# Where three modulation products are summed: the odd layer's shift beside the key/value blocks, the even scale earlier in the feed-forward

### Which function is being tuned?

```python
def _modulation(cvec, w, b):
    m = jax.nn.silu(cvec) @ w + b          # w: 2048 x 6144
    m = m[..., None, :]
    return m[..., :D_MODEL], m[..., D_MODEL:2 * D_MODEL], m[..., 2 * D_MODEL:]

# even layer: c and c_ctx (two vectors through the same weights)
shift, scale, gate = _modulation(c, mod_w, mod_b)
shift_c, scale_c, gate_c = _modulation(c_ctx, mod_w, mod_b)
h = _rmsnorm(x, pre_g) * (1 + scale) + shift
hc = _rmsnorm(ctx, pre_g) * (1 + scale_c) + shift_c
...
x = x + gate * _rmsnorm(y @ w_out, post_g)

# odd layer: c alone
shift, scale, gate = _modulation(c, mod_w, mod_b)
h = _rmsnorm(x, pre_g) * (1 + scale) + shift
...
x = x + gate * _rmsnorm(y @ w_out, post_g)
```

### What does the change do?

The six units change their order, and with it the place of most of them. The odd layer's shift leaves the feed-forward (32 halves in places 22 to 70) and is now done beside the last query block (4 halves), the first key/value block (14) and the second (14), with its four turning instructions directly behind the last of these. The even shift and scale are spread over places 22 to 120 and 130 to 228 of the feed-forward, and are turned in places 120 to 130 and 228 to 238; the even scale is summed by TensorE behind the third of the last four feed-forward blocks and its bias added at place 250. The odd scale is done with 24 halves beside attention and 8 beside the output product, the odd gate with 2 beside the output product and 30 beside the odd layer's input products.

```diff
-MOD_UNITS = [("ev_gate", 1), ("od_shift", 1), ("ev_shift", 2), ("ev_scale", 2), ("od_scale", 1), ("od_gate", 1)]
+MOD_UNITS = [("ev_gate", 1), ("ev_shift", 2), ("ev_scale", 2), ("od_shift", 1), ("od_scale", 1), ("od_gate", 1)]
+HEAD_HALVES = ((0,), (1, 2), (3,), (4, 5))
 MOD_VECTORS = dict(MOD_UNITS)
...
         gate_out = sem("gate_out")
-        mod_scales = sem("mod_scales")
         xy_done = sem("xy_done")
...
             load_mod("ev_gate", "ev", 2, 1, KT)
-            first_loads("od_shift", "od", 0)
-            load_mod("od_shift", "od", 0, 1, KT)
             first_loads("ev_shift", "ev", 0)
...
             load_mod("ev_scale", "ev", 1, 1, KT)
-            first_loads("od_scale", "od", 1, "ev_scale")
-            load_mod("od_scale", "od", 1, 1, KT // 2 - 1)
+            first_loads("od_shift", "od", 0, "ev_scale")
+            load_mod("od_shift", "od", 0, 1, 12)
...
-            def head_slots(i, slots, loads=True):
+            def head_loads(i, j):
+
+                for c in HEAD_HALVES[j]:
+                    load_half("od_scale", "od", 1, 3 * i + 1 + c // 2, c % 2)
+
+            def head_slots(i, slots):
                 for j in slots:
...
                         nc.gpsimd.tensor_copy(v_stage2, v_tok2[:, :, span(i * HD, HD)]).then_inc(v_staged, 1)
-                    if loads:
-                        load_half("od_scale", "od", 1, KT // 2 + 1 + 2 * i + j // 2, j % 2)
+                    head_loads(i, j)
...
             stage_q(0, 0)
-            load_mod("od_scale", "od", 1, KT // 2 - 1, KT // 2 + 1)
+            load_mod("od_shift", "od", 0, 12, KT)
+            first_loads("od_scale", "od", 1, "od_shift")
             with pool.Fori(0, 3) as i:
                 head_slots(i, range(4))
-            head_slots(3, range(3), False)
-            for half in range(2):
-                load_half("od_scale", "od", 1, KT - 1, half)
+            head_slots(3, range(3))
+            head_loads(3, 3)
+            load_mod("od_scale", "od", 1, 13, KT)
             first_loads("od_gate", "od", 2, "od_scale")
...
-            act.wait_ge(mod_scales, 2)
             first_pairs(2, b + 1, mod_cols[:, EV_SCALE, :], mod_cols[:, EV_SHIFT, :])
...
                     elif 17 <= p < 22:
-                        turn("ev_gate", 1, 0, ff_temp, p, 17)
-                    elif 22 <= p < 70:
-                        halves("od_shift", *spread(p, 22, 70, 32))
-                    elif 70 <= p < 75:
-                        turn("od_shift", 0, 0, ff_temp, p, 70)
-                    elif 75 <= p < 155:
-                        halves("ev_shift", *spread(p, 75, 155, 32, 3, 4))
-                    elif 155 <= p < 165:
-                        turn("ev_shift", 0, 1, ff_temp, p, 155)
-                    elif 165 <= p < 244:
-                        halves("ev_scale", *spread(p, 165, 244, 32, 3, 4))
-                    elif 244 <= p < 254:
-                        turn("ev_scale", 0, 2, raw_temp, p, 244)
-                    if p == 132:
-                        mod_out(0, [(OD_SHIFT, col("od_mod_b", 0, KT)), (EV_GATE, col("ev_mod_b", 32, KT))])
+                        turn("ev_gate", 0, 0, ff_temp, p, 17)
+                    elif 22 <= p < 120:
+                        halves("ev_shift", *spread(p, 22, 120, 32, 3, 4))
+                    elif 120 <= p < 130:
+                        turn("ev_shift", 0, 1, ff_temp, p, 120)
+                    elif 130 <= p < 228:
+                        halves("ev_scale", *spread(p, 130, 228, 32, 3, 4))
+                    elif 228 <= p < 238:
+                        turn("ev_scale", 0, 2, raw_temp, p, 228)
+                    if p == 68:
+                        mod_out(0, [(EV_GATE, col("ev_mod_b", 32, KT))])
                         nc.vector.tensor_tensor(mod_cols[:, EV_GATE, :], mod_cols[:, EV_GATE, :],
...
                         mod_out(1, [(EV_SHIFT, col("ev_mod_b", 0, KT)), (EV_SHIFT_C, col("ev_mod_b", 0, KT))])
+                    if p == 250:
+                        mod_out(2, [(EV_SCALE, col("ev_mod_b", KT, KT)), (EV_SCALE_C, col("ev_mod_b", KT, KT))])
+                        for d in (EV_SCALE, EV_SCALE_C):
+                            nc.vector.scalar_tensor_tensor(mod_cols[:, d, :], mod_cols[:, d, :], 1.0, col("ev_pre_g", 0, KT),
+                                                           ALU.add, ALU.mult)
                 return go
...
             residual_sums(4, TT * NBLK, lambda: add_to_residual([0]))
-            mod_out(2, [(EV_SCALE, col("ev_mod_b", KT, KT)), (EV_SCALE_C, col("ev_mod_b", KT, KT))])
-            for d in (EV_SCALE, EV_SCALE_C):
-                nc.vector.scalar_tensor_tensor(mod_cols[:, d, :], mod_cols[:, d, :], 1.0, col("ev_pre_g", 0, KT),
-                                               ALU.add, ALU.mult).then_inc(mod_scales, 1)
-            dve.wait_ge(mod_scales, 2)
             first_pairs(2, BLOCK["evq"], mod_cols[:, EV_SCALE, :], mod_cols[:, EV_SHIFT, :])
...
                     else:
-                        halves("od_scale", i, 1)
+                        halves("od_shift", i, 1)
                 split_lo(b + 2, [3])
...
             rope(q_sb[1].rearrange("p (t h d) -> p t h d", t=TT, h=FT), FT)
-            run_ahead(BLOCK["evkv"], each("od_scale", 4, (1, 2, 1, 2)))
+            run_ahead(BLOCK["evkv"], each("od_shift", 4, (3, 4, 4, 3)))
             dve.wait_ge(acc_free, 2 + ACC["evkv"] + 2)
...
             rope(q_sb[0][:, 0:512].rearrange("p (t h d) -> p t h d", t=TT, h=2), 2)
-            run_ahead(BLOCK["evkv"] + 1, each("od_scale", 10, (1, 2, 1, 2)))
+
+            def last_keys_beside(m):
+
+                each("od_shift", 18, (4, 4, 4, 2))(m)
+                if m == 3:
+                    mod_turn("od_shift", 0, 0, 3, raw_temp)
+
+            run_ahead(BLOCK["evkv"] + 1, last_keys_beside)
...
                     split_lo(ahead[0], [ahead[1]])
-                    mod_step("od_scale", KT // 2 + 2 * i + j // 2, j % 2)
+                    for c in HEAD_HALVES[j]:
+                        mod_step("od_scale", 3 * i + c // 2, c % 2)
                     if j == 3 and not first:
...
-                gate = each("od_gate", 4 * (n - 1), (1, 1, 0) if n == 3 else (1, 1, 1, 1)) if n else None
-
                 def go(m):
-                    if n == 0 and m == 2:
-                        mod_turn("od_scale", 0, 0, 3, raw_temp)
-                    if n == 2 and m == 2:
-                        mod_out(3, [(OD_SCALE, col("od_mod_b", KT, KT))])
+                    if n < 2:
+                        halves("od_scale", 24 + 4 * n + m, 1)
+                    elif n == 2:
+                        turn_parts("od_scale", 0, 1, 3, raw_temp, m, 1)
+                    elif m == 0:
+                        mod_out(3, [(OD_SHIFT, col("od_mod_b", 0, KT)), (OD_SCALE, col("od_mod_b", KT, KT))])
                         nc.vector.scalar_tensor_tensor(mod_cols[:, OD_SCALE, :], mod_cols[:, OD_SCALE, :], 1.0,
                                                        col("od_pre_g", 0, KT), ALU.add, ALU.mult)
+                    else:
+                        halves("od_gate", m - 1, 1)
                     if n and m == 1:
...
                         gained_products(n - 1)
-                    if n:
-                        gate(m)
                 return go
...
-            gate_steps = [(1, 1, 1, 0)] * 2 + [(1, 0, 1, 0)] * 2 + [(0, 0, 0, 0)] + [(1, 1, 1, 1)] * 2 + [(2, 2, 0, 0)]
+            gate_steps = [(1, 1, 1, 1), (1, 1, 1, 0), (1, 1, 1, 0), (1, 0, 1, 0), (0, 0, 0, 0), (2, 2, 2, 1), (2, 2, 2, 1), (2, 2, 0, 0)]
             for n in range(8):
...
                         gate_sum(n - 5)
-                    each("od_gate", 10 + sum(sum(c) for c in gate_steps[:n]), gate_steps[n])(m)
+                    each("od_gate", 2 + sum(sum(c) for c in gate_steps[:n]), gate_steps[n])(m)
                     if n == 7 and m == 2:
...
                         pe.wait_ge(a_ready, KT * m + 2 * j - 6)
-                    elif j == 3 and m == 2:
-                        pe.wait_ge(mod_cols_ready, 3)
                     for k in range(2):
...
                             step_tokens, b_hi, b_lo, hid_ready, FT, base)
+                    if last and bi == 2:
+                        sum_mod("ev_scale", 2, 2)
...
             ff_outer(0, 0)
-            ff_hidden(1, 0)
-            ff_outer(1, 4)
-            for g, unit in ((2, "od_shift"), (3, "ev_shift")):
-
-                def sum_beside(s):
+
+            def first_hidden(g, unit, vectors, u):
+
+                def beside(s):
                     if s == 3:
                         pe.wait_ge(acc_free, 2 + ACC["ff"] + 8 * g)
-                        sum_mod(unit, 2, g - 2)
-
-                wide_product(BLOCK["ff"] + 8 * g, ACC["ff"] + 8 * g, 0, sum_beside)
-                pe.wait_ge(mod_cols_ready, g - 1)
-                ff_hidden(g, 1)
-                ff_outer(g, 4 * g, g == FF_GROUPS - 1)
-            sum_mod("ev_scale", 2, 2)
+                        sum_mod(unit, vectors, u)
+
```

(16 more changed lines are left out.)

### Where does the old version spend its time?

How to read it: one execution, slowest core, us unless ns; L and a number is a source line. 1 busy time by engine, 2 the same in 40 slices (tenths; PEclk the granted TensorE clock), 3 DMA queues, 4 the chain that set the end, 5 groups by cost and what they waited for, 6 DMA issues and landing times.

```text
span 1886.9 us, 26488 instructions
## 1 busy us (share of the span) xinstructions
PE 1820.1 (96%) x10068; PEld 1573.7 (83%) x10068; DVE 1457.7 (77%) x1671; ACT 900.3 (48%) x1158; POOL 116.1 (6%) x217
## 2 busy tenths in 40 slices
PE   6999999999999999999999979999999998999997
PEld 6999978788888888888888768888888887888986
DVE  4799996778878898898788987745677677887854
ACT  5343456464434543443344447523556545445452
POOL 0100000100110000000000000000111000000000
PEclk9999999999999999999999989999999999999999
DMA  7865545948998788777977747645544684768662
GB/s 263 291 195 183 159 155 194 331 156 278 325 318 279 240 287 281 234 243 260 266 244 250 262 157 266 200 158 177 168 145 158 242 291 140 252 223 260 209 223 89
DMA packets 189737, 426.94 MB, mean 226 GB/s; under 512 B 12352, under 2 KB 12736, under 8 KB 187840
## 3 DMA queue, kind: packets, MB, share of 16 engines
q1 hardware_dynamic: 161984, 324.80, 50.7%
q0 software_dynamic: 27648, 100.68, 16.3%
HBM read 421.23 MB, written 4.21 MB: 225 GB/s over the span
## 4 chain that ended last, share of the span: by engine, by line
PE 81%; DVE 11%; DMA 4%; ACT 2%; issue 2%; SPq 0%; DVEq 0%; POOLq 0%; ACTq 0%; POOL 0%
PE banks L1831 18%; PE banks L1854 12%; PE banks L1855 12%; PE banks L1856 12%; PE banks L1833 9%; PE banks L1819 4%; PE banks L1820 4%; PE banks L1821 4%; DVE w_lo L1053 3%; DMA mod_raw<-in_ev_mod_w 2%; DVE mod_sum L1242 2%; PE banks L1894 2%; DVE mod_sum L1092 2%; PE banks L2120 1%; PE banks L2136 1%
## 5 line engine op out<-in xcount | busy, mean ns | idle before, releaser
L530 ACT ACTIVATE w_hi<-raw 128x1024 fp32r<-128x1024 f32 x552 | 579.2, 1058 | 697.9 <-PE banks L1856 330.9
L1053 DVE TENSOR_TENSOR w_lo<-raw,w_hi 128x1024 fp32r<-128x1024 f32 x552 | 666.8, 1221 | 233.5 <-ACT w_hi L530 231.4
L1831 PE MATMUL banks<-a_pair,w_hi 128*128 128x512 f32 x1536 | 546.1, 400 | 1.8 <-DVE w_lo L1053 1.5
L1833 PE MATMUL banks<-a_pair,w_lo 128*128 128x256 f32 x1536 | 431.9, 281 | 0.0
L1831 PEld LDWEIGHTS banks<-a_pair,w_hi 128*128 128x128 f32 x1536 | 289.3, 188 | 74.3 <-DVE w_lo L1053 2.2
L1092 DVE SCALAR_TENSOR_TENSOR mod_sum<-mod_raw,silu_c,mod_sum 128x1024 f32<-128x1024 f32 x240 | 301.5, 1280 | 48.0 <-DMA mod_raw<-in_ev_mod_w 24.0
L1854 PE MATMUL banks<-w_hi,b_hi 128*128 128x512 f32 x832 | 326.2, 392 | 4.2 <-DVE w_lo L1053 4.2
L1856 PE MATMUL banks<-w_hi,b_lo 128*128 128x512 f32 x832 | 323.9, 389 | 0.0
L1855 PE MATMUL banks<-w_lo,b_hi 128*128 128x512 f32 x832 | 323.7, 389 | 0.0
L1833 PEld LDWEIGHTS banks<-a_pair,w_lo 128*128 128x128 f32 x1536 | 290.9, 189 | 0.1
L1819 PE MATMUL banks<-a_pair,w_hi 128*128 128x256 f32 x768 | 222.1, 289 | 3.3 <-DVE w_lo L1053 2.9
(11 more groups left out here) (202 smaller groups left out, 1612.3 us busy)
## 6 DMA issues: line engine op xcount, KB each, us to landing
raw<-in_w_ff SPq DMA_DIRECT2D x128, 1024.0 KB, 6.7
mod_raw<-in_ev_mod_w POOLq DMA_DIRECT2D x96, 512.0 KB, 5.2
mod_raw<-in_od_mod_w POOLq DMA_DIRECT2D x96, 512.0 KB, 5.4
raw<-in_w_in SPq DMA_DIRECT2D x40, 1024.0 KB, 5.1
raw<-in_ev_w_in SPq DMA_DIRECT2D x40, 1024.0 KB, 5.8
raw<-in_od_w_in SPq DMA_DIRECT2D x32, 1024.0 KB, 6.7
raw<-in_w_out SPq DMA_DIRECT2D x16, 1024.0 KB, 5.3
raw<-in_ev_w_out SPq DMA_DIRECT2D x16, 1024.0 KB, 6.9
```

Source lines behind the costliest of these rows:

```text
L530: nc.scalar.activation(w_hi[:, s % SLOTS], raw[:, s // 2, KPS * (s % 2):KPS * (s % 2) + KPS, :], ACT.Copy).then_inc(hi_ready, 1)
L1053: nc.vector.tensor_tensor(w_lo[:, s % SLOTS], raw[:, s // 2, KPS * (s % 2):KPS * (s % 2) + KPS, :], w_hi[:, s % SLOTS].bitcast(F32), ALU.s ...
L1831: nc.tensor.matmul(out[:, f, :], wh, rows[:, :, k, :], start=s == 0 and t == 0, stop=False, skip_group_check=True)
L1833: last = nc.tensor.matmul(out[:, f, T:2 * T], wl, rows[:, 0, k, :], start=False, stop=s == STEPS - 1 and t == KPS - 1, skip_group_check=True)
```

### What were the times without the change?

| | |
|---|---|
| median of the runs | 1888.36 us |
| the profiled execution, its own time | 1888.55 us |
| its span | 1886.9 us |
| TensorE busy | 1820.1 us (96%) |
| VectorE busy | 1457.7 us (77%) |
| ScalarE busy | 900.3 us (48%) |
| mod_step multiply-adds (line 1092) | 240 x 1280 ns |
| splits, low part (line 1053) | 552 x 1221 ns |
| VectorE busy, DMA share, GB/s, 1050 to 1075 us (last feed-forward group) | 23.21 of 25 us, 0.82, 273 |
| the same, 1250 to 1300 us (key/value blocks) | 24.03 of 50 us, 0.51, 176 |
| the same, 1400 to 1450 us (attention) | 37.73 of 50 us, 0.46, 157 |
| the same, 1700 to 1750 us (odd layer's gate product) | 34.98 of 50 us, 0.84, 274 |

### What did the forecast say?

The prediction took TensorE (96% busy) to bound the kernel, so only its waits count. Its terms, -6.5 + 4.6 + 1.5 + 1.5 + 1 = +2.1 us, gave 1890.5 us, range 1883.5 to 1898 us.

### Did it help?

The edit cost 2.1% of the run time.

The changed kernel took 1925.82 us (median, 1923.35 to 1930.13), the kernel before 1887.09 us over the same runs. The ratio is 1.0206, with a 95% interval of 1.0182 to 1.023: the change costs about 39 us.

What follows compares the result with a forecast made beforehand.

Steps and rivals of the forecast that it cites:

- The feed-forward would win 6.5 us: In the feed-forward: the 2.6 us wait, about 3.4 of 4.2 us and some 0.5 us of bias operations go.
- The same work would come back in three places: At the first head, odd layer's input product and attention: moved work costs 4.6, 1.5 + 1.5 and 1 us.
- The turning instructions would cost 4.6 us at the first head: Behind the second key/value block: four turning instructions of 1.13 to 1.16 us delay the first softmax by 4.6 us.
- The slower clock behind a new gap: At the first head: a slower clock after a new gap, one reason for the range's upper part, to 1898 us.
- The odd layer's product would cost 1.5 + 1.5 us: Odd input product: four halves in a row at first, 1.5 us; 18 halves in the last three blocks, 1.5 us.
- the term for the further half: At the start of the odd layer's input product: four halves in a row instead of three; 1.5 us more.
- Attention would cost 1 us: In attention: half a multiply-add more per head nearly fits beside TensorE; 1 us more.
- A faster time if the first head had slack: At the first head: score and gating steps can run ahead, so 4.6 us and late loads cost nothing; 1882 us.

### Why was the prediction wrong?

The prediction was 1890.5 us (1883.5 to 1898), a difference that hardly shows; the kernel took 1925.82 us, 38.7 us more than the 1887.09 us before. The main cause is that VectorE waited for transfers: the 28 halves moved beside the two key/value blocks came too slowly through their buffer of two, which made TensorE stand for 20.3 us at the first head (18.5 us came back when only these transfers were left out), and the same happened on a smaller scale with the odd gate's halves beside the odd layer's product (15.5 us). In the following, a stretch is the time between two marks of the trace; one goes from the scaling instruction of the norm behind the feed-forward to the first head's probabilities (206.2 us before, 235.0 us after), one is the odd layer's input products and pooling (217.8 us before, 229.2 us after). Point by point:

**The feed-forward would win 6.5 us.** The size held: the feed-forward is 7.9 us shorter (755.5 instead of 763.4 us). TensorE's waits for low parts fell from 4.2 to 0.6 us and its 2.6 us wait for the turned sum went. Doing only the early turn and sum, with the odd shift still in the feed-forward, left the kernel at 1889.33 us against 1887.17 us, inside its interval. That run doesn't show the gain without the freed time; it doesn't exclude it either, since TensorE stood for 6.2 us behind one late transfer in its trace. Which part of the change wins the 7.9 us is thus not shown.

**The same work would come back in three places.** Here the prediction failed. It counted four: the turning instructions ahead of the first softmax, four halves in a row in the odd layer's first block, 18 halves in its last three, and half a multiply-add more per head. It gave the 28 halves in the two key/value blocks no time at all. As work they do fit: VectorE was busy there for 24.03 of 50 us before, 12 halves included, and the 16 that are new are 20 us of work in some 87 us. Their transfers don't fit. The halves pass through a buffer of two, so a half can only be fetched when the half two places earlier has been added, and each transfer takes 5.0 us from issue to landing there. (The kernel before already showed 5.5 us for its nine loads from 1225 to 1300 us.) Four halves and two splits took 12.84 us where TensorE needs 10.9 us for two steps. VectorE takes all in program order, so it fell behind until its last half was added at 1331.4 us, and with it the first softmax, which began at 1336.37 us. TensorE then stood for 20.3 us at the first head. Leaving only these transfers out, with every VectorE instruction kept, brought the kernel from 1925.8 to 1907.3 us, and the stretch from 235.0 to 211.6 us.

**The turning instructions would cost 4.6 us at the first head.** This was about right: with the transfers gone, a wait of 4.0 us was left there and the stretch was 5.4 us longer than before. No run took the turning instructions away, so that they are the whole of it is argued. The slower clock behind a new gap, which the upper end of the range was for, is there too but small: the four multiplications behind the 20.3 us took 3.42 instead of 1.88 us.

**The odd layer's product would cost 1.5 + 1.5 us.** This was too small by a factor of nearly four: the stretch grew by 11.4 us. VectorE's waits for the odd gate's transfers rose from 7.9 us in 3 waits to 22.2 us in 14, and TensorE's waits for VectorE there from 2.5 to 11.6 us. In the first blocks, ahead of 1680 us, these waits grew only from 1.5 to 2.2 us, so the term for the further half there is not the one that was mis-sized; behind 1680 us, where the last three blocks and their 18 halves stand, they grew from 1.0 to 9.3 us. With those transfers left out alone the kernel took 1910.3 us, and the stretch fell to 212.3 us, 5.5 us below the 217.8 us of before, though all multiply-adds stood in their new places. The prediction looked at the share of DMA time (0.84) and argued with bandwidth. Here a transfer took 5.2 us to land (median), about as long as in the key/value blocks at a share of 0.62, and VectorE waited for it in the same way. How much of it the busy DMA engines add at this place was not tried.

**Attention would cost 1 us.** From the first head's probabilities to the odd norm the time grew by 4.3 us, and the largest part found is elsewhere: TensorE waits 3.5 us for the sum of the odd scale behind the third output block, whose last turning instruction stands behind that block's last splits. The prediction had no term for it. That this wait is the whole of the 4.3 us was not tried.

**A faster time if the first head had slack.** It had little or none: with the transfers gone, TensorE still stood for 4.0 us behind the turning instructions, 4.9 us of work.

Two rivals for the main cause were tried. The profile puts the 20.3 us down to GpSimd, which copied the second head's query only at 1338.07 us, behind its last eight loads of the odd shift and two of the odd scale. With that copy ahead of them the kernel took 1929.3 us and the wait was 21.4 us, now put down to VectorE. And the amount of VectorE's work is not it: with the transfers of both units left out and all work kept the kernel took 1884.8 us, ratio 0.9992 (0.998 to 1.0004).

How much of the round trip is bytes was tried with transfers of half the size in the key/value blocks, in a single execution: landing fell from 5.0 to 3.6 us, the stretch from 235.0 to 221.3 us. The Trainium skill, "DMA: Bandwidth & Descriptors", section "Anatomy of one DMA — SWDGE (gpsimd) path", in its table of two cost components, gives a transfer on this path about 2.0 us plus its bytes over 436 GB/s; as an estimate by that page 512 KB would take 3.2 us and 256 KB 2.6 us. The traces agree with a fixed part of that order (2.2 us, estimated from the two medians) and not with the slope: beside the weights' stream 256 KB less saved 1.4 us.

What stays open: whether a buffer of three or four halves would make the new order a gain. It was not tried, nor was any other place for the turning instructions. With the transfers of both units gone altogether the kernel only came level with the one before, which speaks against a large gain.

### What carries over to other kernels?

Work that an engine does on streamed data has two prices: its busy time, and the pace of its buffer. With two places that is two pieces per round trip from "used" to "landed again". Here that was about 3.2 us for a half (12.84 us for four halves and two splits) against 1.28 us of work, so an engine that is half idle could still not take four halves in every two steps of 5.44 us. Before moving such work into a stage that looks empty, divide the stage's time by that pace and compare with the count. That is the least that it takes: 28 halves at 3.2 us are 90 us in blocks of 87 us, and they took 103.6 us here (1227.85 to 1331.4 us), as VectorE also had the keys' norm and rotation to do between them. And where the engine takes its work in program order, look at what stands directly behind the last piece.

### What did the runs show of the hardware?

- The landing of a 512 KB load on GpSimd's queue was 5.0 us (median) in the key/value blocks although the DMA engines were busy only 0.60 to 0.62 of that time, and 5.5 us there in the kernel before at a share of 0.51; that of 256 KB was 3.6 us.
- While TensorE stood for 20.3 us its granted clock fell to 0.50 (1.2 GHz). The four multiplications behind the wait took 3.42 us instead of 1.88 us, and from 1342 us on the clock was 1.00 (2.4 GHz) again. In the run with a wait of only 4.0 us the same four took 3.76 us, at a granted clock of 0.50 from 1319.7 to 1323 us: the longer stop did not cost more behind it. A mean over a window that holds a stop (0.80 from 1300 to 1350 us) says little of what the clock cost.
- A releaser in the list of waits can be only the last of several: 20.3 us stood against GpSimd's name, and moving its copy gave nothing (1929.3 us).
